# The order of the tiles in the second pass of an attention and retention mixer

**Profile.** How to read it: one execution, slowest core, us unless ns; L and a number is a source line. 1 busy time by engine, 2 the same in 40 slices (tenths; PEclk the granted TensorE clock), 3 DMA queues, 4 the chain that set the end, 5 groups by cost and what they waited for, 6 DMA issues and landing times. The chain is left out here.

```text
span 1494.5 us, 23471 instructions
## 1 busy us (share of the span) xinstructions
PE 1346.8 (90%) x8829; PEld 696.5 (47%) x8829; DVE 807.7 (54%) x2192; ACT 492.9 (33%) x945; POOL 166.1 (11%) x220
## 2 busy tenths in 40 slices
PE   7899999999989999989995999889993999999970
PEld 5534455555554444446653776535552333333320
DVE  3344275788677789766774666426665311111106
ACT  3244234543556772256662333210001111111110
POOL 0110000000000000000004333000001133321110
PEclk9999998999999999999997999989996999999995
DMA  7346020001040000400008999676311699999939
GB/s 186 111 146 183 28 58 1 1 1 29 1 169 19 20 29 14 148 8 2 2 1 272 419 419 420 289 250 255 136 43 48 229 396 415 407 406 408 411 146 358
DMA packets 78075, 257.13 MB, mean 172 GB/s; under 512 B 31970, under 2 KB 33794, under 8 KB 57336
## 3 DMA queue, kind: packets, MB, share of 16 engines
q1 hardware_dynamic: 54144, 149.20, 27.6%
q0 software_dynamic: 20992, 98.85, 17.0%
q10 hardware_dynamic: 2848, 7.88, 1.4%
HBM read 235.64 MB, written 32.75 MB: 180 GB/s over the span
## 5 line engine op out<-in xcount | busy, mean ns | idle before, releaser
L677 PE MATMUL x_psZ<-w,uT 128*128 128x512 f32 (+1 forms) x960 | 366.2, 563 | 1.6 <-PEq L74 1.6
L677 PEld LDWEIGHTS x_psZ<-w,uT 128*128 128x128 f32 (+1 forms) x960 | 159.6, 184 | 180.8 <-issue 175.4
L2103 PE MATMUL e_psG<-e_wgu,e_xT 128*32 128x512 f32 x1536 | 171.3, 598 | 2.8 <-DVE e_xT L2156 1.6
L2165 DVE TENSOR_TENSOR e_h<-e_gate,e_psG 128x256 f32<-128x256 f32 x24 | 14.7, 613 | 234.4 <-ACT e_gate L2133 234.4
L1671 PE MATMUL o_ps<-o_w,k_mixT 128*128 128x512 f32 x256 | 116.1, 600 | 0.0
L1140 DVE TENSOR_SCALAR_CACHE_REDUCE x_junk<-sc,x_mid 128x384 bf16<-128x384 f32 (+3 forms) x128 | 109.2, 909 | 1.1
L2103 PEld LDWEIGHTS e_psG<-e_wgu,e_xT 128*32 128x32 f32 x1536 | 48.5, 110 | 108.4 <-issue 108.4
L2088 PE MATMUL e_psY<-e_wd,e_hT 128*32 128x512 f32 x768 | 87.4, 595 | 1.1 <-ACT e_hT L2139 1.1
L1396 PE MATMUL s_psK<-k_identity,s_ring 128*128 128x128 f32 x512 | 65.6, 284 | 17.3 <-DMA s_ring<-in_cache_k,k_quarter_id 17.0
L395 PE MATMUL x_psG<-uT,k_mixT 128*128 128x384 f32 (+1 forms) x192 | 72.7, 498 | 3.8 <-PEq L74 3.8
L1119 ACT ACTIVATE mask_s<-sc_s,x_nmid 64x2112 bf16<-64x2112 f32 x32 | 65.7, 2052 | 21.4 <-DVE x_nmid L1136 21.3
(11 more groups left out here) (354 smaller groups left out, 1995.4 us busy)
## 6 DMA issues: line engine op xcount, KB each, us to landing
e_wgu<-in_w_gate SPq DMA_DIRECT2D x32, 1024.0 KB, 8.9
e_wgu<-in_w_up SPq DMA_DIRECT2D x32, 1024.0 KB, 13.0
e_wd<-in_w_down SPq DMA_DIRECT2D x32, 1024.0 KB, 13.8
w<-in_w_in SPq DMA_DIRECT2D x6, 2048.0 KB, 9.0
skew<-bias_rows SPq DMA_DIRECT2D x8, 576.0 KB
n_x<-in_x_prompt SPq DMA_DIRECT2D x8, 512.0 KB, 4.2
w<-skew SPq DMA_DIRECT2D x8, 512.0 KB, 5.7
o_w<-in_w_out SPq DMA_DIRECT2D x4, 1024.0 KB, 7.5
```

Of the source, the lines that this page charges most:

```text
L677: mm = nc.tensor.matmul(psZ[u % 2][rows, :of.stop - of.start], A["uT"][:, k, cols_of(i)], w[:, c, k, of], start=(k == 0), stop=(k == KD - ...
L2103: mm = nc.tensor.matmul(psG[strip(s), v, :].rearrange("p (c f) -> p c f", c=2), xT[:, v, k, strip(s)], wgu[:, slot_of(v, s), :, k, :], sta ...
```

**Starting point.**

| | before |
|---|---|
| time, median of 3 runs | 1500.03 us (1499.24 to 1502.81) |
| profiled execution, its own time | 1496.7 us |
| its span | 1494.5 us |
| TensorE matmuls (PE) busy | 1346.8 us, 90% |
| VectorE (DVE) busy | 807.7 us, 54% |
| ScalarE (ACT) busy | 492.9 us, 33% |
| projections of the mixers, line 677 | 366.2 us |

**Computes.**

```python
u = _rmsnorm(hp, ln1_g[l])
z = u @ w_in
qa, ka, va, qi, ki, wi, qr, kr, vr, gr = jnp.split(z, splits, axis=-1)
qa = _rmsnorm(qa.reshape(b, t, H_ATT, HEAD_DIM), q_g)      # attention: heads normalised
ka = _rmsnorm(ka.reshape(b, t, H_ATT, HEAD_DIM), k_g)
...
qr, kr = _rotary(qr, pos), _rotary(kr, pos) * RET_DK ** -0.5   # retention
# each query attends to its top 256 keys by the index score (qi, ki, wi)
score = jnp.where(key_pos <= q_pos, score, -jnp.inf)
_, idx = lax.top_k(score, k_top)
att = _attend_selected(qa, ka[idx], va[idx], idx, pos, rel_bias)
ret_o, s_fin = _retention_prompt(qr, kr, vr)
hp = hp + _merge(att, ret_o, gr, gn_g, gn_b, w_out)
hp = hp + _hmoe(_rmsnorm(hp, ln2_g), ...)                  # 32 experts
```

**Change tried.** The second pass takes tiles 0 to 7 and then the sample's tile; the first pass keeps its order. Where tile 6's values are copied to `va[6]`, ScalarE waits for a new semaphore that VectorE raises after the choice of the last block of queries. The wait for the stored sample state moves from the second attention tile to the first.

```diff
     order = [NT] + list(range(NT))
+    order_2 = list(range(TILES))
...
+        chosen = sem("chosen")
...
             for a in range(TILES):
-                i = order[a]
+                i = order_2[a]
...
-                i = order[p % TILES]
+                i = order[p] if p < TILES else order_2[p - TILES]
...
-                n = rows_of(order[q])
+                n = rows_of((order_2 if kind in ("qa", "ka") else order)[q])
...
                     else:
+                        if i == 6:
+                            act.wait_ge(chosen, 1)
                         dst = A["va"][:n, i, :]
...
                 else:
-                    if q == 1:
+                    if q == 0:
                         act.wait_ge(s0_stored, 16 * 2 * DB)
...
                         choose(i)
+                        if i == NT - 1:
+                            dve.sem_inc(chosen, 1)
```

More of the change, by code:

```diff
@@ L793, in take @@
                 q = p % TILES
-                i = order[q]
+                i = order[q] if p < TILES else order_2[q]
                 n = rows_of(i)
@@ L828, in take_turned @@
             def take_turned(kind, q):
-                i = order[q]
+                i = (order_2 if kind in ("qa", "ka") else order)[q]
                 n = rows_of(i)
@@ L887, in _ @@
                 if p >= TILES and c < 2 and u < UNITS:
-                    n = rows_of(order[p - TILES])
+                    n = rows_of(order_2[p - TILES])
                     act.wait_ge(ssq_ready[c], p - TILES + 1)
@@ L995, in sum_squares @@
             def sum_squares(a, c):
-                n = rows_of(order[a])
+                n = rows_of(order_2[a])
                 dve.wait_ge(z_taken, SECOND + 3 * a + c + 1)
```

**Forecast.** TensorE was taken to bound the mixers, so its waits and the stage's end count. -5 + 8.4 + 1.5 + 3.2 = +8 us, less a little at the seam, gave 1507.3 us, between 1502.5 and 1511.5.

**Outcome.** The kernel now needs 0.67% more time.

The changed kernel takes 1505.97 us, the median of seven runs (1504.27 to 1512.33), against 1500.03 us before (1496.6 to 1502.81, seven runs). The ratio is 1.0067, with a 95% interval from 1.0047 to 1.0087: slower, by about 0.7%. Four of the seven runs took 1504.3 to 1506.0 us and three 1511.3 to 1512.3 us, so the median is softer than its digits look.

The account below looks back on a forecast made before the run.

Parts of the forecast that it names:

- the seam: Where the second pass begins: a full tile there removes TensorE's 3.40 us wait and the slowed score matmuls, -5 us.
- new wait: Tile 6's value copy, three units earlier: ScalarE waits for VectorE's last choice, and TensorE stands still for 8.4 us.
- lower clock: Behind TensorE's wait for the held copies: it runs at a lower clock, +1.5 us.
- the end of the stage: Behind the last projection: VectorE's norms and the sample's choice no longer fit beside short projections; 6.6 us tail, +3.2 us.
- further gain at the seam: Where the second pass begins: a little more gain beyond the -5 us, taken off the +8 us sum.

**Why the prediction was right.**

The forecast was 1507.3 us, slower, from four terms: -5 us at the seam of the two passes, +8.4 us for a new wait, +1.5 us for a lower clock behind it, +3.2 us at the end of the stage; 0.7 us more went off for further gain at the seam. Measured were 1505.97 us for the kernel, 5.9 us more than before, and +8.1 us for the stage. The mechanism was right in each term. That the sum came so near is in part luck: the seam gave 1.1 us more than forecast (6.8 against 5.7 us) and the clock behind the wait took 1.1 us more, and the two misses cancel. Three of the seven runs, at 1511.3 to 1512.3 us, lie at the upper edge of the stated range, 1502.5 to 1511.5 us.

- *Main cause: the value copy of tile 6 has to wait for VectorE's key choices.* The new order brings that copy from unit 50 to unit 47, into a buffer that the choices use as scratch until 605.1 us. ScalarE stood for 16.01 us and TensorE for 8.55 us. The other terms (-6.8, +2.6 and +3.3 us) nearly cancel, and the stage grew by 8.1 us. Put alone into the old order, the wait made the same hole of 8.55 us and a kernel slower by 1.1% (1514.41 against 1498.93 us). With the new order kept and the scratch elsewhere, the hole was gone and the kernel was level with before (1495.83 against 1498.93 us). Both directions are shown, not argued.
- *Why the forecast of 8.4 us was so near.* It was read from two rows of the kernel before: ScalarE's copy at 590.71 us, VectorE's last choice ending at 605.1 us. The distance, 14.4 us, is how much later the copy must come if all ahead of both stays as it is; it came 14.5 us later. TensorE's share is less by what it can still do: one projection of 7.03 us.
- *One engine's wait became another's through order.* TensorE did not need the held copy but a later one, of the transposes, which took 0.68 us and was ready to run from 591 us on. ScalarE's three copies began at 605.21, 605.71 and 606.28 us, in program order. The Trainium skill, "TensorE: Matmul & The Clock Gate", table at the head, calls ScalarE's queue a strict FIFO; the trace agrees with these three starts.
- *The clock behind the wait: 1.5 us forecast, 2.6 us measured.* The granted clock was 0.52 for 5.5 us behind the hole; two projections took 16.06 instead of 13.90 us, four transposes 1.08 instead of 0.60 us. With the wait alone in the old order the same hole cost 1.5 us (14.93 and 1.09 us), so the forecast lay within what two such holes differ by.
- *The seam: -5 us forecast, -6.8 us measured.* The term named the wait of 3.40 us and the slow matmuls right behind it. It left out the low clock further on: two projections there took 15.70 us before and 13.90 us after. This part is not firm: with the old order and the wait put in alone, so with the same seam, the same two took 14.00 us and the next two 15.60 instead of 13.90 us. The explanation, that a full tile at the seam keeps TensorE busy, was right but not the whole: with the sample's tile second instead of last, 5.30 us were gained up to projection 33, but waits of 1.94 and 5.05 us and a slow pair stood behind the short projections, and the kernel took 1502.07 us against 1498.93 us. One halving step held ScalarE from 483.10 to 487.27 us there, longer than a short projection takes (3.67 us), and the copies come on top. At the end of the pass, behind the last halving step, ScalarE made TensorE wait at none of the three.
- *The end: 3.2 us forecast, 3.25 us measured* (9.88 against 6.63 us behind the last projection). The forecast gave VectorE's last mask write 6.6 us behind that projection without showing how it was counted; it ended 6.9 us behind, against 3.4 us before. The long end is there in the new order without the wait too (9.58 us), and not in the two kernels with a full tile last (6.66 and 6.65 us).

What stays open is the time behind the mixers. From the attention's first matmul to the end of the span the traces show 854.4 us (before), 858.8 us (after), 859.2 us (the wait alone), 854.8 us (no wait) and 862.3 us (sample second). No instruction there was changed. One part is a clock that rose later at the start of the attention: from its first to its third group of score matmuls it is 12.87 us before and with no wait, and 14.0 to 14.4 us in the other three. The rest was not followed.

**What to carry to other kernels.**

When a reordering brings a write forward into a buffer that serves as somebody's scratch, look up in the trace when that somebody is done and when the write comes today: the difference is how much later the write will come, and here the copies behind it on ScalarE were late with it, needed or not. Before accepting such a wait, look for scratch that is dead by then; here another buffer took away all of it. Raise the signal where the scratch is last read, too: here that was one instruction earlier, at 603.80 us (line 1026), and not at 605.06 us; what that would give back was not tried. A short tile is best put where the engines beside TensorE have little to do: among the halving steps it cost waits for ScalarE, and last in the stage it made the end 3.25 us longer, for VectorE.

**What the runs showed of the hardware.**

The loss at TensorE's lower clock is not fixed by the length of the idle time ahead of it. Ahead of the attention's first matmul TensorE idled 4.48 us in the kernel before and 4.51 us with the sample's tile second, and the granted clock was low in the 4 us behind it in both (0.50 and 0.55); yet the second group of score matmuls took 1.99 us in the one (clock 1.00) and 3.63 us in the other (0.54), and 1.99 us again behind 6.20 us of idling in the kernel without the wait. Behind two holes of the same 8.55 us, the two projections took 16.06 and 14.93 us. So a difference of 1 to 2 us between two traces at such a place need not come from the change.
